# Two-layer hybrid decoder: a second x tile in flight, another order of the sample's chain, and FFN products of sample and last tile by turns

**Profiler page.** One profiled execution on the slowest core, in us unless ns is written; L12 is line 12 of the kernel. 1 busy time (PEld: TensorE's weight loads), 2 busy tenths in 40 slices (PEclk: granted clock), 3 DMA queues, 4 the chain that ended last, 5 costly groups with the idle time before them and its releaser, 6 DMA issues.

```text
span 2055.3 us, 31254 instructions; the slowest of 8 cores (2034.4 to 2055.3 us)
## 1 busy us (share of the span) xinstructions
PE 1882.0 (92%) x11792; PEld 927.2 (45%) x11792; DVE 865.9 (42%) x1499; ACT 646.1 (31%) x1170; POOL 127.9 (6%) x187
## 2 busy tenths in 40 slices
PE   5599875899899999999989999999989999999996
PEld 2344343455434454544444444445533444444454
DVE  3245432454535124233257667454552423314136
ACT  2456725466521210101121222256642110110115
POOL 2000000001011010000010000100111000000000
PEclk8799977999999999999999999999999999999999
DMA  9734252444593654442052000624556533023004
GB/s 172 154 105 105 58 100 34 67 68 62 80 131 42 94 81 68 67 74 32 1 93 32 1 2 6 103 42 65 77 76 112 80 55 62 1 32 63 1 1 166
DMA packets 114334, 136.92 MB, mean 67 GB/s; under 512 B 8261, under 2 KB 78125, under 8 KB 114157
## 3 DMA queue, kind: packets, MB, share of 16 engines
q0 software_dynamic: 90640, 99.76, 32.9%
q1 hardware_dynamic: 21597, 32.96, 5.8%
q10 hardware_dynamic: 1952, 2.21, 0.3%
HBM read 212.66 MB, written 14.58 MB: 111 GB/s over the span
## 4 chain that ended last, share of the span: by engine, by line
PE 82%; ACT 4%; DVE 4%; DMA 4%; issue 3%; SPq 2%; ACTq 1%; POOL 0%; DVEq 0%; POOLq 0%
PE pb L696 76%; SPq L480 2%; DMA slots<-w_up 2%; PE pb L1126 1%; DVE hA L1845 1%; ACT hA L1390 1%; DMA W<-ck 1%; PE pb L1023 1%; PE pb L926 1%; DMA W<-conv_a_w 1%; PE pb L1146 0%; PE pb L1116 0%; DMA KT<-x_p 0%; DVE W L1925 0%; DVE hA L1907 0%
## 5 line engine op out<-in xcount | busy, mean ns | idle before, releaser
L696 PE MATMUL pb<-hA,slots 128*128 128x512 bf16 x4480 | 994.0, 382 | 24.7 <-DVE hA L1845 7.6
L696 PEld LDWEIGHTS pb<-hA,slots 128*128 128x128 bf16 x4480 | 437.2, 99 | 552.0 <-issue 49.9
L2128 DVE TENSOR_TENSOR W<-W,pb 128x512 bf16<-128x512 f32 x168 | 115.3, 687 | 482.7 <-PE pb L696 482.7
L1656 ACT ACTIVATE W<-pb 128x512 f32<-128x512 f32 x168 | 100.3, 597 | 684.8 <-PE pb L696 684.8
L696 PE MATMUL pb<-W,slots 128*128 128x512 bf16 x1408 | 309.2, 381 | 3.7 <-DVE W L2204 3.7
L2149 DVE TENSOR_TENSOR xT<-xT,pb 128x512 f32<-128x512 f32 x256 | 172.5, 686 | 109.2 <-PE pb L696 108.6
L696 PEld LDWEIGHTS pb<-W,slots 128*128 128x128 bf16 x1408 | 137.1, 98 | 168.4 <-issue 7.8
L1845 DVE SCALAR_TENSOR_TENSOR hA<-xT,prm,W 128x512 bf16<-128x512 f32 x192 | 131.6, 746 | 131.6 <-ACT W L1411 131.6
L1860 DVE TENSOR_TENSOR xT<-xT,pb 128x512 f32<-128x512 f32 x128 | 84.8, 684 | 77.5 <-PE pb L696 77.5
L696 PE MATMUL pb<-slots 128*128 128x512 bf16 x512 | 114.1, 382 | 0.0
L1390 ACT ACTIVATE hA<-xT 128x4096 bf16<-128x4096 f32 x24 | 86.8, 3615 | 14.2 <-DVE xT L1860 11.1
(11 more groups left out here) (281 smaller groups left out, 1460.6 us busy)
## 6 DMA issues: line engine op xcount, KB each, us to landing
W<-ck POOLq DMA_DIRECT2D x32, 512.0 KB, 6.2
W<-cv POOLq DMA_DIRECT2D x32, 512.0 KB, 7.1
slots<-w_gate POOLq DMA_DIRECT2D x12, 768.0 KB, 10.3
slots<-w_up POOLq DMA_DIRECT2D x12, 768.0 KB, 15.4
slots<-w_down POOLq DMA_DIRECT2D x6, 1536.0 KB, 23.5
W<-W SPq DMA_DIRECT2D x96, 67.5 KB, 2.7
slots<-w_in_odd POOLq DMA_DIRECT2D x10, 512.0 KB, 11.4
slots<-wq_x POOLq DMA_DIRECT2D x8, 512.0 KB, 11.1
```

The lines of the kernel that those rows point to most:

```text
L696: inst = p.e.matmul(out, lhsT=l, rhs=r, start=start and i == 0, stop=stop and i == n - 1)
L1656: p.e.activation(out=silu_buf(p), in_=bk(("g", l, f, t))[:, :], func=AF.Silu).then_inc(*T.tick("a_silu", (l, f, t), frees=("g", l, f, t)))
L2128: p.e.tensor_tensor(out=act[:, f - g_first(g), t, :], in0=silu_buf(p), in1=bk(("u", l, f, t))[:, :], op=ALU.mult).then_inc(*T.tick("v_act" ...
```

**Starting point.**

| | before |
|---|---|
| median of 3 runs | 2058.14 us (2054.72 to 2376.84) |
| profiled execution, time | 2056.85 us |
| profiled execution, span of the slowest core | 2055.3 us |
| spans of the 8 cores | 2034.4 to 2055.3 us |
| mean granted TensorE clock on that core | 0.952 |
| PE busy | 1882.0 us (92%), 11792 matmuls, as many weight loads |
| DVE, ACT, POOL busy | 865.9, 646.1, 127.9 us |
| DMA | 136.92 MB, mean 67 GB/s |

**Computes.**

```python
# x: (2048, 1024) per prompt, (1, 1024) per sample row; two layers, DFF = 2816
for layer in (0, 1):
    h = rmsnorm(x)
    if layer == 0:                      # even mixer
        p = h @ w_in_even               # 1024 -> 1536
        za = p[:, :512] * sigmoid(p[:, 512:1024]); zb = p[:, 1024:]
        ya = silu(layernorm(causal_depthwise_conv31(za, state_a)))
        yb = (multiscale_pool(zb, state_b) @ w_grp) * scale
        x = x + concat(ya, yb) @ w_out_even
    else:                               # odd mixer: spatial gate and short conv
        ...
    x = x + cross_attention(rmsnorm(x), k, v)     # 4 heads, 256 memory tokens
    h = rmsnorm(x)
    x = x + (silu(h @ w_gate) * (h @ w_up)) @ w_down
y = rmsnorm(x)
# outputs: y of prompt and sample, k and v of the memory, new mixer states
```

**Change tried.** Five things are done. x gets six more staging buffers, in the upper half of hA; tile 1 is loaded as a whole, after the first half of the input weights, and tile 2 begins earlier. The transpose of the conv weights and the building of CW move behind the input projection of tile 0. The order of the sample's steps between the last input projection and attention is another one on PE, ACT and DVE, with five of the eight q projections of tile 0 ahead of attention. In the FFN, from unit 2 on, the sample's gate and up products are issued one by one between those of tile 3, each right behind the wide product with the same weights. The down products go likewise with tile 3 (tile 1 in the last group).

```diff
-        xs = [ktw, vpw, av(slots, 40960, ...), av(slots, 45056, ...)]
+        xs = [ktw, vpw] + [av(hA, o, [128, D], F32) for o in (S3, S3 + 4096, S3 + 8192, S3 + 12288, 8192, 12288)]
...  sp_prog
+            p.wait_ge("d_win0", 2)
+            for s in range(4):
+                sp_x(p, 1, s)
             for t in PT4:
-                if t < 3:
-                    sp_x(p, t + 1, 0)
-                    sp_x(p, t + 1, 1)
...
-                if t < 3:
+                if 0 < t < 3:
                     sp_x(p, t + 1, 2)
                     sp_x(p, t + 1, 3)
-                else:
+                if t < 2:
+                    sp_x(p, t + 2, 0)
+                    sp_x(p, t + 2, 1)
...  sp_x, xbuf
-            return s if t == 0 else s % 2
+            return 4 * t + s if t < 2 else s % 2
...  pe_prog
-            p.wait_ge("d_w4", 7)
-            b = p.bank("w4")
-            e.transpose(out=pb[b][:, 0:128], in_=R2, ...)
             p.wait_ge("p_const", "rms")
             pe_rms(p, "mix0", 0)
...
             pe_in(p, 0)
+            p.wait_ge("d_w4", 7)
+            b = p.bank("w4")
+            e.transpose(out=pb[b][:, 0:128], in_=R2, ...)
             pe_x(p, 1, range(4))
...
+            pe_rms(p, "x0", 0)
+            pe_out(p, "m0", Wout_e, yTe, 2)
             pe_hist(p, 0)
-            pe_rms(p, "x0", 0)
-            pe_out(p, "m0", Wout_e, yTe, 2, (0, 4))
+            pe_pool(p, 3)
+            pe_conv(p, 3)
             pe_hist(p, 1)
-            pe_out(p, "m0", Wout_e, yTe, 2, (4, 8))
+            pe_rms(p, "x0", 1)
+            pe_tok(p, "sa", ...)
             pe_ln(p, "a", S)
-            pe_pool(p, 3)
-            pe_pool_sample(p)
-            pe_conv(p, 3)
-            pe_rms(p, "x0", 1)
-            pe_out_sample(p, "m0", Wout_e, yS)
-            pe_rms(p, "x0", S)
-            pe_tok(p, "sa", ...)
             pe_tok(p, "sb", ...)
             pe_tok(p, "pa", ...)
             pe_tok(p, "pb", ...)
+            pe_pool_sample(p)
+            p.wait_ge("d_wq", 0)
+            pe_q(p, 0, 0, 0, 3)
+            pe_out_sample(p, "m0", Wout_e, yS)
+            pe_ln(p, "a", 3)
+            pe_q(p, 0, 0, 3, 5)
             pe_kt(p)
+            pe_rms(p, "x0", S)
...  pe_gu (FFN)
+            if t == 3 and u >= 2:
+                pe_gu_both(p, l, f)
+                return
...
+        def pe_gu_both(p, l, f):
...
+                for kc in range(8):
+                    w = gu[u % 2][j][:, kc, q * 128:(q + 1) * 128]
+                    i = p.e.matmul(pb[b][:, :], lhsT=w, rhs=hT[3][:, kc, :], start=kc == 0, stop=kc == 7)
...
+                    i = p.e.matmul(pb[bs][:, c0:c0 + NS], lhsT=w, rhs=hS[:, kc, :], start=kc == 0, stop=kc == 7)
...  pe_down (FFN), in the same manner: dn weights, act[:, j, t, :] and actS[:, j, :]
...  pe_ffn
-                    for t in (0, 1, 2, 3, S):
-                        pe_down(p, l, g, t)
+                    for t in PT4:
+                        pe_down(p, l, g, t, both=t == 3)
                     continue
                 pe_down(p, l, g, 0)
-                pe_down(p, l, g, S)
-                pe_down(p, l, g, 1)
+                pe_down(p, l, g, 1, both=True)
                 if l == 0:
                     pe_rms(p, "mix1", S)
```

More of the change, by code:

```diff
@@ L45 @@
 SEMS = [
-    "d_r1", "d_w4", "d_mem", "d_wsf", "d_bs", "d_w00", "d_poolw", "d_hista", "d_histb", "d_histd", "d_xs0", "d_xs1", "d_xs2", "d_xs3", "d_xsmp",
[1 row of a table added]
     "d_win0", "d_win1", "d_wout", "d_kvw0", "d_kvw1", "d_kvw2", "d_stg0", "d_stg1", "d_kre", "d_vre", "d_z40", "d_z41", "d_mem1", "d_kvq0", "d_kvq1", "d_stg2", "d_wq", "d_wo",
@@ L296, in build_program @@
         vpw = Vp[:, :, :].rearrange("p a b -> p (a b)").bitcast(F32)
-        xs = [ktw, vpw, av(slots, 40960, [128, D], F32), av(slots, 45056, [128, D], F32)]
+        xs = [ktw, vpw] + [av(hA, o, [128, D], F32) for o in (S3, S3 + 4096, S3 + 8192, S3 + 12288, 8192, 12288)]
         tok = [av(W, 14336 + 2048 * i, [128, 512], F32) for i in range(2)]
@@ L308, in build_program @@
         R1 = av(W, 14464, [128, 128], F32)
[L309 to L312, removed]
+        R2 = av(W, 2048, [128, 128], F32)
+        ii = av(W, 2816, [128, 16], I32)
+        mask32 = av(W, 2560, [128, 32], F32)
+        m32b = av(W, 2688, [128, 32], F32)
         sta = ktw[0:120, 0:1024].rearrange("p (j f) -> p j f", f=256)
@@ L405, in sp_prog @@
             e.dma_start(out=xsS, in_=x_s[:, :]).then_inc(*T.land("d_xsmp", 0))
+            p.wait_ge("d_win0", 2)
+            for s in range(4):
+                sp_x(p, 1, s)
             for t in PT4:
-                if t < 3:
-                    sp_x(p, t + 1, 0)
-                    sp_x(p, t + 1, 1)
-                else:
+                if t == 3:
                     sp_hist(p, 0)
@@ L457, in xbuf, with xsem @@
         def xbuf(t, s):
-            return s if t == 0 else s % 2
+            return 4 * t + s if t < 2 else s % 2
+        def xsem(t, s):
+            return "d_xs%d" % (2 + t if t < 2 else s % 2)
         def sp_x(p, t, s):
             i = xbuf(t, s)
[L463 to L467, removed]
+            if t == 2 and s < 2:
+                p.wait_ge("m_x", (0, s, 1))
+            elif t > 1:
+                p.wait_ge("m_x", (t, s - 2, 1) if s >= 2 else (t - 1, s + 2, 1))
+            p.e.dma_start(out=xs[i], in_=x_p[t * 512 + s * 128:t * 512 + (s + 1) * 128, :]).then_inc(*T.land(xsem(t, s), (t, s)))
         def sp_z4(p, t, half):
@@ L705, in pe_prog @@
             e.transpose(out=pb[b][:, 0:128], in_=R1, identity=ident_f[:]).then_inc(*T.tick("m_prm", "prm"))
-            p.wait_ge("d_w4", 7)
-            b = p.bank("w4")
-            e.transpose(out=pb[b][:, 0:128], in_=R2, identity=ident_f[:]).then_inc(*T.tick("m_prm", "w4"))
             p.wait_ge("p_const", "rms")
@@ L718, in pe_prog @@
             pe_in(p, 0)
+            p.wait_ge("d_w4", 7)
+            b = p.bank("w4")
+            e.transpose(out=pb[b][:, 0:128], in_=R2, identity=ident_f[:]).then_inc(*T.tick("m_prm", "w4"))
             pe_x(p, 1, range(4))
@@ L740, in pe_prog @@
                     pe_kv(p, 3)
+            pe_rms(p, "x0", 0)
+            pe_out(p, "m0", Wout_e, yTe, 2)
             pe_hist(p, 0)
-            pe_rms(p, "x0", 0)
-            pe_out(p, "m0", Wout_e, yTe, 2, (0, 4))
+            pe_pool(p, 3)
+            pe_conv(p, 3)
             pe_hist(p, 1)
-            pe_out(p, "m0", Wout_e, yTe, 2, (4, 8))
+            pe_rms(p, "x0", 1)
+            pe_tok(p, "sa", lambda c: aS[1][:, c, :], NS, ("v_za", S))
             pe_ln(p, "a", S)
-            pe_pool(p, 3)
-            pe_pool_sample(p)
-            pe_conv(p, 3)
-            pe_rms(p, "x0", 1)
-            pe_out_sample(p, "m0", Wout_e, yS)
-            pe_rms(p, "x0", S)
-            pe_tok(p, "sa", lambda c: aS[1][:, c, :], NS, ("v_za", S))
             pe_tok(p, "sb", lambda c: aS[0][:, c, :], NS, ("a_zb", S))
@@ L756, in pe_prog @@
             pe_tok(p, "pb", lambda c: zb[:, c, 512:527], 15, ("a_zb", (3, 3)))
+            pe_pool_sample(p)
[4 more added lines that the diff above has]
+            pe_q(p, 0, 0, 3, 5)
             pe_kt(p)
-            pe_attn(p, 0, lambda part: pe_out(p, "m0", Wout_e, yTe, 3, part), lambda: pe_ln(p, "a", 3))
+            pe_rms(p, "x0", S)
+            pe_attn(p, 0, lambda part: pe_out(p, "m0", Wout_e, yTe, 3, part))
             pe_ffn(p, 0)
@@ L784, in pe_prog @@
             pe_tok(p, "pd", lambda c: gd[:, c, 512:514], 2, ("v_gd", (3, 3)))
-            pe_attn(p, 1, lambda part: pe_out(p, "m1", Wout_o, yTo, 3, part), lambda: None)
+            pe_attn(p, 1, lambda part: pe_out(p, "m1", Wout_o, yTo, 3, part))
             pe_ffn(p, 1)
@@ L791, in pe_x @@
                 i = xbuf(t, s)
-                p.wait_ge("d_xs%d" % i, (t, s))
+                p.wait_ge(xsem(t, s), (t, s if t > 1 else 3))
                 for kq in range(2):
@@ L996, in pe_q, with pe_attn @@
                 proj(p, ("q", l, t, fc), lambda kc: Wq[:, kc, fc * 128:(fc + 1) * 128], hT[t % 2]).then_inc(*T.tick("m_q", (l, t, fc)))
-        def pe_attn(p, l, mixer_out, ln_last):
+        def pe_attn(p, l, mixer_out):
             e = p.e
@@ L1040, in pe_attn @@
             p.wait_ge("d_wq", l)
-            pe_q(p, l, 0, 0, 3)
-            ln_last()
-            pe_q(p, l, 0, 3, 8)
+            pe_q(p, l, 0, 5 if l == 0 else 0, 8)
             p.wait_ge("v_h", ("x%d" % l, S))
@@ L1166, in pe_gu @@
             p.wait_ge("v_h", ("ffn%d" % l, t))
+            if t == 3 and u >= 2:
+                pe_gu_both(p, l, f)
+                return
             for j, kind in enumerate("gu"):
                 proj(p, (kind, l, f, t), lambda kc: gu[u % 2][j][:, kc, q * 128:(q + 1) * 128], hT[t]).then_inc(*T.tick("m_" + kind, (l, f, t)))
+        def pe_gu_both(p, l, f):
+            u = unit_of(f)
+            n = UNITS[u][2]
+            q = f - UNITS[u][1]
+            if q == 0:
+                p.wait_ge("v_h", ("ffn%d" % l, S))
```

(73 more changed lines are left out.)

**Predicted.** TensorE was taken to bound the kernel, busy 92% of the span. Terms 18 + 5 + 4 + 20 + 4 - 3 = 48 us of gain gave 2010 us, range 1978 to 2040.

**After the run.** The kernel now needs 1.3% less time.

| | before | after |
|---|---|---|
| median | 2056.04 us (5 runs) | 2030.43 us (5 runs) |
| ratio, 95% interval | | 0.9869 (0.9849 to 0.9889) |
| profiled span, slowest core | 2055.3 us | 2028.8 us |
| spans of the cores | 2034.4 to 2055.3 us | 2014.6 to 2028.8 us |
| granted clock on that core | 0.952 | 0.959 |

The account below looks back on a forecast made before the run.

Parts of the forecast that it names:

- the sample's chain: Between last input projection and attention: waits of 32.8 us filled by the new order, 20 us back; low-clock slices 4 us.
- the start: Kernel start up to the first convolution: 18 us from x, 5 from conv weights, 4 from the clock.
- The FFN: Moving 576 projection and 288 down products gains 0, weight load staying exposed; sample's norm at layer ends loses 2 x 1.5 us.
- PE bounds, and only its gaps can give something: Whole kernel: TensorE busy 92% of the span; only gaps on it or work taken off it can move the end.
- The wait for x: Start: TensorE waits 18.73 us for tile 1's third block, held by its shared buffer; six more buffers save 18 us.
- The wait for the conv weights: Start: TensorE waits 8.73 us for rearranged conv weights; 5 us saved, tile 0's square ending only some microseconds earlier.
- The clock after the long idle time: Start: after the idle time eight transposes take 1.94 us instead of 1.04; some 4 us of slow work go too.
- a broken stream of wide products: FFN: interleaving makes each of 864 products cost 60 ns, not 28, losing 28 us; with sample's waits only moved, about 2060 us.

**Why the prediction held in direction and was too high in size.**

The prediction was 48 us of gain to 2010 us, in a range of 1978 to 2040; measured were 2030.43 us, a gain of 27 us (ratio 0.9869). That is less than the 2% to which 0.58 had been given; within 2% had 0.39. **The main cause of the gain is the new order of the sample's chain**: it cut PE's waits between the last input projection and the first sample score from 48.5 to 28.8 us, and with that order alone undone the kernel took 2051.4 us (ratio 0.9969). The second cause is the earlier load of x: with the start alone undone it took 2040.0 us. The FFN part gives some of it back: with the sample's products put back into blocks of their own the kernel took 2022.7 us (ratio 0.9836, its interval just touching that of the whole change).

By the start times of the same products, median over the cores, the start was to bring 27 us and brought 12.5; the sample's chain was to bring 24 and brought 20.1; behind it 3 were to be lost and 7.6 were. Most of what is missing lies in the start.

- *PE bounds, and only its gaps can give something.* Right: PE busy went from 1882.0 to 1880.6 us while the span of the slowest core fell by 26.5.
- *The wait for x: 18 of 18.73 us.* The prediction had the third block's transfer wait for its shared buffer. The buffer was not the last to come: the transposes that read it ended at 58.4 us, and SyncE, whose program issues the transfer, was busy to 68.4 us with the 32 copies of the convolution's input that stand ahead of it (kernel before, core 1):

```profile
47.11 21.30 SPq L480 DMA_DIRECT2D W<-W  x32
68.51 0.52 SPq L467 DMA_DIRECT2D KT<-x_p  x1
```

So some 9 of the 18.73 us went by before the issue, and the rest between issue and product. The change issues all four blocks ahead of these copies, from 25.4 us on, and the wait did go. But a new one of 6.49 us took its place. The conv weights' transpose holds a PSUM bank until VectorE has built CW from it, and that operation had moved behind VectorE's whole share of the first input projection; banks go round, and the transposes of x tile 1 came to this one. The net gain of the start is 12.5 us at the first convolution. Moving the transpose back behind those of x removed the wait, but kept only 1.3 us at the first sample score (2026.9 us, not told apart from the whole change): 3.31 us went to the convolution's own input copies. So 18 us were not to be had by that alone.

- *The wait for the conv weights: 5 of 8.73 us.* Mis-sized, and nothing came of it. The same product also needs the squares of tile 0 from ScalarE, which the prediction put only some microseconds earlier. In the kernel before, on core 1, they ended at 20.99 us, and the product began at 23.56:

```profile
17.37 3.62 ACT L1390 ACTIVATE hA<-xT 128x4096 bf16<-128x4096 f32 x1
23.56 3.57 PE L696 MATMUL pb<-hA,ones_rms 128*128 128x512 bf16 x8
```

That leaves 2.6 us at most on this core, and 0.3 to 2.8 us over the cores (median 0.9), not 5. In place of a gain the product came at 23.1 us (median of the cores, 21.5 before), since the change waits for the four x blocks of tile 0 together. With a semaphore for each block it was back at 21.2 us, 0.3 us ahead of the kernel before, and the kernel took 2024.1 us, not told apart from the whole change.

- *The clock after the long idle time: 4 us.* Most of it was given back by the new wait: after 6.49 idle us the granted clock was 0.50, four transposes took 1.08 us (eight at full clock took 1.04), and the RMS products of tile 1 took 3.57 us in both kernels. Of the 13.2 us by which PE came earlier to the end of the second input projection on the profiled cores, 12.2 are the shorter wait; about 1 us is left for the clock.
- *The sample's chain: 20 us, and 4 for the clock.* The mechanism and the size of the waits were right: 20.1 us over the cores, 19.6 of them waits by the rows of the profiled cores. As foretold, waits moved to the next link (8.69 us for squares that had run behind the old wait). The 4 us for the clock did not come: from the first convolution to the first sample score PE spent 223 us outside its waits before and 224 after (profiled cores).
- *The FFN: the pairs gain nothing, 2 x 1.5 us lost at the layers' ends.* The first half was right in size: 241 ns for a pair of a wide and a narrow product, 216 + 25 in blocks. That it is the weight load which stays exposed, as the prediction had it, no run shows. The Trainium skill, "TensorE: Matmul & The Clock Gate", section "Wait — 56ns, not 53.3ns?", gives another ground: products do not start closer than about 25 ns, however narrow they are. The trace agrees with that figure (25 ns in blocks, 26 in pairs), and by it, too, the pairing cannot gain. The waits at the layers' ends were as foretold, 1.7 us for the sample's norm in layer 0 and 1.1 us for its residual in layer 1. The loss was mis-sized all the same, about 7 us instead of 3. In layer 0 PE also waits twice, 1.25 and 0.83 us, for VectorE's step on the sample's activation, which by the program frees the held bank. On core 0 the first FFN stretch is 5.2 us longer than with the blocks put back: 3.8 us are the waits for the norm and the activation, and 1.1 us is one block of 48 wide products behind them that took 11.68 us instead of 10.56 (granted clock 0.90 instead of 1.00). At the end of layer 1 such a block took 12.07 us instead of 10.52 on cores 0, 3, 5 and 7; but other cores show slow blocks there without the pairs too, so whether the pairs bring them is not shown. The rest was not followed further.

The strongest way that was named to lose time, a broken stream of wide products, did not occur: a pair took the 241 ns of its two parts.

**What to carry to other kernels.**

Before a wait is counted as gain, look up when the other inputs of the same product are ready: what can be won is the distance to the second-latest, not the length of the wait. Where a transfer is awaited, look up when it was issued and what stood ahead of it in its queue, before its buffer is called the limit. When an evacuation is moved back on its engine, count how long its PSUM bank stays taken and who is next in the ring. Putting narrow products by turns with wide ones of the same weights freed no time here (241 ns for a pair in either order), and it ties the sample's chain to the tile's pace.

**What the runs showed of the hardware that was not expected.**

A wait of 6.49 us cost TensorE its clock as the one of 18.73 us had done. Stretches of the changed kernel around it, on the slowest core (us, busy time of PE, PEld, DVE, ACT and POOL, granted clock, DMA share, GB/s):

```profile
57.40:60.70 3.30, 3.29 (x30) 3.05 (x28) 2.31 (x4) 3.08 (x7) 0.00 (x0) 1.00 1.18 228
60.70:67.10 6.40, 0.00 (x0) 0.00 (x0) 6.08 (x6) 1.00 (x3) 0.00 (x0) 0.72 1.13 232
67.10:70.00 2.90, 2.79 (x20) 2.49 (x20) 0.00 (x0) 1.38 (x2) 0.00 (x0) 0.50 1.11 220
```

The transposes ahead of the wait ran at the full clock (1.00, 2.4 GHz), those behind it at half (0.50, 1.2 GHz). Here the shorter wait therefore gave back its length, but hardly any of the slow time behind it.
